# VectorE's own dependent operations in the late part, ordered by drains and not by a semaphore

### What does this kernel compute?

```python
x1 = layer_norm(DN_ALPHA * x + g1 * (mixed @ w['w_o']), w['ln1_g'], w['ln1_b'])
h2 = x1 * (1 + sc2) + sh2
q = (h2 @ wq).reshape(n, PEER_HEADS, 2, PEER_HALF)          # 8 heads, 2 halves of 128
s1 = jnp.einsum('thc,nc->thn', q[:, :, 0], keys1)           # 128 keys each
s2 = jnp.einsum('thc,nc->thn', q[:, :, 1], keys2)
t1, i1 = lax.top_k(s1, 16)
t2, i2 = lax.top_k(s2, 16)
cand_s = (t1[..., :, None] + t2[..., None, :]).reshape(n, 8, 256)
cand_i = (i1[..., :, None] * 128 + i2[..., None, :]).reshape(n, 8, 256)
top_s, pos = lax.top_k(cand_s, 16)
idx = jnp.take_along_axis(cand_i, pos, axis=-1)
gate = jax.nn.softmax(top_s, axis=-1)
act = jax.nn.gelu(jnp.einsum('td,thkd->thk', h2, u_tab[idx]))
ffn = jnp.einsum('thk,thkd->td', gate * act, v_tab[idx])
y = layer_norm(DN_ALPHA * x1 + g2 * ffn, w['ln2_g'], w['ln2_b'])
```

### What was edited?

`done` no longer waits for a count of `vector_step`: it issues a drain on VectorE, which holds what follows until the operations issued before it have finished. The operations that `tick` wrapped raise no semaphore any more. All places where `done` is called stay where they were, between a `yield` and the dependent operation. `link` keeps its semaphore, and so do signals to other engines. The remaining hunks do the same in the rest of `choose`, `gelu_last`, the sample gates and columns, and `output`.

```diff
--- before.py
+++ after.py
@@ -2438,10 +2438,9 @@
 
 
             norms = [0]
-            tick = link.tick
-
-            def done(n):
-                dve.wait_ge(vector_step, n)
+
+            def done():
+                dve.drain()
 
@@ -2467,29 +2466,29 @@
                 link(ins, signal=x2_used, at=t + 1)
                 yield
                 for u in range(2):
-                    k = tick(nc.vector.bn_stats(stats[0:n, 6 * u:6 * u + 6], x[:, 512 * u:512 * (u + 1)]))
+                    nc.vector.bn_stats(stats[0:n, 6 * u:6 * u + 6], x[:, 512 * u:512 * (u + 1)])
                     yield
-                done(k)
+                done()
                 norms[0] += 1
                 at = norms[0]
                 nc.vector.bn_aggr(stats[0:n, 12:14], stats[0:n, 0:12]).then_inc(var_ready, 1)
                 yield
                 dve.wait_ge(root_ready, at)
-                k = tick(nc.vector.reciprocal(stats[0:n, 15:16], stats[0:n, 14:15]))
-                yield
-                done(k)
-                k = tick(ts(x, x, stats[0:n, 12:13], stats[0:n, 15:16], SUB, MUL))
-                yield
-                done(k)
-                k = tick(tt(x, x, ln[0:n, 0, :], MUL))
-                yield
-                done(k)
-                k = tick(tt(x, x, ln[0:n, 1, :], ADD))
-                yield
-                done(k)
-                k = tick(tt(h2[0:n, t, :], x, bc[0:n, 2, :], MUL))
-                yield
-                done(k)
+                nc.vector.reciprocal(stats[0:n, 15:16], stats[0:n, 14:15])
+                yield
+                done()
+                ts(x, x, stats[0:n, 12:13], stats[0:n, 15:16], SUB, MUL)
+                yield
+                done()
+                tt(x, x, ln[0:n, 0, :], MUL)
+                yield
+                done()
+                tt(x, x, ln[0:n, 1, :], ADD)
+                yield
+                done()
+                tt(h2[0:n, t, :], x, bc[0:n, 2, :], MUL)
+                yield
+                done()
                 link(tt(h2[0:n, t, :], h2[0:n, t, :], bc[0:n, 1, :], ADD), signal=h2_ready, at=t + 1)
                 yield
 
@@ -2560,70 +2559,70 @@
                 src = src[0:m, 256 * h:256 * (h + 1)].rearrange("p (e n) -> p e n", e=2)
                 best, at, whole, low = t1v[0:m], ti[0:m], cand[0:m], halves[0:m]
                 for e in range(2):
-                    n = tick(nc.vector.max(best[:, e, 0:8], src[:, e, :]))
-                yield
-                done(n)
+                    nc.vector.max(best[:, e, 0:8], src[:, e, :])
+                yield
+                done()
                 for e in range(2):
-                    tick(nc.vector.max_index(at[:, e, 0:8], best[:, e, 0:8], src[:, e, :]))
+                    nc.vector.max_index(at[:, e, 0:8], best[:, e, 0:8], src[:, e, :])
                 yield
                 for e in range(2):
-                    n = tick(nc.vector.match_replace(low[:, e, :], best[:, e, 0:8], src[:, e, :], LOW))
-                yield
-                done(n)
+                    nc.vector.match_replace(low[:, e, :], best[:, e, 0:8], src[:, e, :], LOW)
+                yield
+                done()
                 for e in range(2):
-                    n = tick(nc.vector.max(best[:, e, 8:16], low[:, e, :]))
-                yield
-                done(n)
+                    nc.vector.max(best[:, e, 8:16], low[:, e, :])
+                yield
+                done()
                 for e in range(2):
-                    n = tick(nc.vector.max_index(at[:, e, 8:16], best[:, e, 8:16], low[:, e, :]))
-                yield
-                done(n)
+                    nc.vector.max_index(at[:, e, 8:16], best[:, e, 8:16], low[:, e, :])
+                yield
+                done()
                 square, cube = [m, TOP, TOP], [m, 2, TOP, TOP]
-                n = tick(tt(whole.rearrange("p (i j) -> p i j", i=TOP), along(best[:, 0, :], square, 2),
-                            along(best[:, 1, :], square, 1), ADD))
-                tick(nc.vector.tensor_copy(tif[0:m], at))
...
                     return
                 tt(coef[:, t, part], cv, cv[:, 0:1].to_broadcast([P, TOP]), SUB).then_inc(gate_ready, 1)
-                n = tick(stt(ids, posf[:, 0, :], float(KEYS), posf[:, 1, :], MUL, ADD))
-                yield
-                done(n)
+                stt(ids, posf[:, 0, :], float(KEYS), posf[:, 1, :], MUL, ADD)
+                yield
+                done()
@@ -2646,13 +2645,13 @@
 
                 gate_t = coef[:, n // PH, TOP * (n % PH):TOP * (n % PH + 1)]
                 dve.wait_ge(gate_exps, n + 1)
-                k = tick(red(ssum[:, 0:1], gate_t, AX.X, ADD))
-                yield
-                done(k)
-                k = tick(nc.vector.reciprocal(ssum[:, 0:1], ssum[:, 0:1]))
-                yield
-                done(k)
-                tick(tt(gate_t, gate_t, ssum[:, 0:1].to_broadcast([P, TOP]), MUL))
+                red(ssum[:, 0:1], gate_t, AX.X, ADD)
+                yield
+                done()
+                nc.vector.reciprocal(ssum[:, 0:1], ssum[:, 0:1])
+                yield
+                done()
+                tt(gate_t, gate_t, ssum[:, 0:1].to_broadcast([P, TOP]), MUL)
                 yield
 
             def gelu_of(n):
@@ -2668,12 +2667,12 @@
                 if n % PH == PH - 1:
                     for u in range(2):
                         dve.sem_inc(bank_free[JOB[f"wide{n // PH}_{u}"][0]], 1)
-                k = tick(tt(y, x, x, MUL))
-                yield
-                done(k)
-                k = tick(ts(y, y, 0.044715, 1.0, MUL, ADD))
-                yield
-                done(k)
+                tt(y, x, x, MUL)
+                yield
+                done()
+                ts(y, y, 0.044715, 1.0, MUL, ADD)
+                yield
+                done()
                 tt(y, y, x, MUL).then_inc(gelu_arg, 1)
                 yield
 
...
@@ -2786,27 +2785,27 @@
                         link(tt(h2[0:n, t, part], bank(job)[0:n, :], g, MUL), job=job)
                     yield
                 x = h2[0:n, t, :]
-                k = tick(stt(x, x1[:, t, :] if t < NT else x1_s, ALPHA, x, MUL, ADD))
-                yield
-                done(k)
+                stt(x, x1[:, t, :] if t < NT else x1_s, ALPHA, x, MUL, ADD)
+                yield
+                done()
                 for u in range(2):
-                    k = tick(nc.vector.bn_stats(stats[0:n, 6 * u:6 * u + 6], x[:, 512 * u:512 * (u + 1)]))
+                    nc.vector.bn_stats(stats[0:n, 6 * u:6 * u + 6], x[:, 512 * u:512 * (u + 1)])
                     yield
-                done(k)
...
```

More of the change, by code:

```diff
@@ L2579, in choose @@
                 yield
-                done(n)
+                done()
                 square, cube = [m, TOP, TOP], [m, 2, TOP, TOP]
-                n = tick(tt(whole.rearrange("p (i j) -> p i j", i=TOP), along(best[:, 0, :], square, 2),
-                            along(best[:, 1, :], square, 1), ADD))
-                tick(nc.vector.tensor_copy(tif[0:m], at))
+                tt(whole.rearrange("p (i j) -> p i j", i=TOP), along(best[:, 0, :], square, 2),
+                            along(best[:, 1, :], square, 1), ADD)
@@ L2585, in choose @@
+                nc.vector.tensor_copy(tif[0:m], at)
                 yield
-                done(n)
-                n = tick(nc.vector.max(cv[0:m, 0:8], whole))
+                done()
+                nc.vector.max(cv[0:m, 0:8], whole)
                 yield
-                done(n)
-                tick(nc.vector.max_index(cp[0:m, 0:8], cv[0:m, 0:8], whole))
-                n = tick(nc.vector.match_replace(spare[0:m], cv[0:m, 0:8], whole, LOW))
+                done()
+                nc.vector.max_index(cp[0:m, 0:8], cv[0:m, 0:8], whole)
@@ L2592, in choose @@
+                nc.vector.match_replace(spare[0:m], cv[0:m, 0:8], whole, LOW)
                 yield
-                done(n)
-                n = tick(nc.vector.max(cv[0:m, 8:16], spare[0:m]))
+                done()
+                nc.vector.max(cv[0:m, 8:16], spare[0:m])
                 yield
-                done(n)
-                n = tick(nc.vector.max_index(cp[0:m, 8:16], cv[0:m, 8:16], spare[0:m]))
+                done()
+                nc.vector.max_index(cp[0:m, 8:16], cv[0:m, 8:16], spare[0:m])
@@ L2598, in choose @@
                 yield
-                done(n)
-                tick(ts(pos[0:m, 0, :].bitcast(U32), cp[0:m], 4, None, ALU.logical_shift_right))
-                n = tick(ts(pos[0:m, 1, :].bitcast(U32), cp[0:m], TOP - 1, None, ALU.bitwise_and))
+                done()
+                ts(pos[0:m, 0, :].bitcast(U32), cp[0:m], 4, None, ALU.logical_shift_right)
+                ts(pos[0:m, 1, :].bitcast(U32), cp[0:m], TOP - 1, None, ALU.bitwise_and)
                 yield
-                done(n)
@@ L2604, in choose @@
-                n = tick(nc.vector.tensor_copy(posf[0:m], pos[0:m].bitcast(U32)))
+                done()
```

(47 more changed lines are left out.)

### What does the profiler show before the change?

The page is one execution under the profiler, slowest core; times in us unless marked ns, Lnnn a source line. Parts: engine busy times, 40 slices in busy tenths (PEclk is TensorE's granted clock), DMA queues, the critical chain, the costliest instruction groups (busy, mean ns, idle before and its releaser), DMA issues.

```text
span 2401.3 us, 32030 instructions
## 1 busy us (share of the span) xinstructions
PE 2029.8 (85%) x10334; PEld 842.7 (35%) x10334; DVE 1668.0 (69%) x3942; ACT 300.4 (13%) x655; POOL 1273.8 (53%) x1559
## 2 busy tenths in 40 slices
PE   5999999988879997888888779999777777777677
PEld 4444444443445676633233213333111111111111
DVE  3799798874554438867667786756787988677753
ACT  2112222232012112111100010101000000000000
POOL 0343232223433323566666666766676777777774
PEclk8999999989998998999999999999999999999999
DMA  8776776588667664999999999999999999999996
GB/s 301 240 258 229 224 243 222 195 305 278 217 203 238 230 218 176 374 407 405 402 403 406 405 357 406 401 403 409 411 409 354 373 409 409 409 409 407 410 409 274
DMA packets 264363, 794.63 MB, mean 331 GB/s; under 512 B 33296, under 2 KB 64756, under 8 KB 263576
## 3 DMA queue, kind: packets, MB, share of 16 engines
q0 software_dynamic: 191008, 680.63, 74.7%
q1 hardware_dynamic: 73216, 112.20, 13.4%
HBM read 781.60 MB, written 11.11 MB: 330 GB/s over the span
## 4 chain that ended last, share of the span: by engine, by line
DMA 20%; POOL 17%; PE 8%; issue 7%; DVE 7%; ACT 0%; PEldq 0%; POOLq 0%; ACTq 0%; DVEq 0%; PEld 0%
DMA arena<-in_peer_v,arena 18%; POOL arena L986 17%; PE banks L1632 5%; DVE arena L2864 3%; DMA arena<-in_peer_u,arena 2%; PE banks L1011 1%; PE banks L1606 1%; PE banks L1583 0%; PE banks L1663 0%; ACT L1946 0%; DVE arena L2807 0%; PE banks L1648 0%; DVE arena L2810 0%; DVE arena L2567 0%; DVE arena L2570 0%
## 5 line engine op out<-in xcount | busy, mean ns | idle before, releaser
L1632 PE MATMUL banks<-arena 128*32 128x512 f32 x2048 | 933.2, 607 | 251.3 <-DMA arena<-in_peer_v,arena 247.4
L2864 DVE CUSTOM_DVE_ANT_0 arena<-arena,banks 128x1024 f32<-128x1024 f32 x496 | 602.3, 1216 | 299.7 <-DMA arena<-in_peer_u,arena 295.4
L986 POOL DMA_INDIRECT arena<-in_peer_u,arena x520 | 500.5, 963 | 268.7 <-issue 143.0
L986 POOL DMA_INDIRECT arena<-in_peer_v,arena x520 | 496.3, 954 | 240.4 <-issue 132.6
L1632 PEld LDWEIGHTS banks<-arena 128*32 128x32 f32 x2048 | 182.9, 110 | 917.0 <-DMA arena<-in_peer_v,arena 520.0
L1011 PE MATMUL banks<-arena 128*128 128x128 f32 (+6 forms) x1512 | 376.3, 405 | 6.6 <-DVE arena L2195 2.7
L968 POOL DMA_DIRECT2D arena<-in_cache_k x256 | 137.4, 537 | 328.5 <-issue 208.0
L1700 ACT ACTIVATE arena<-banks 128x512 f32<-128x512 f32 (+12 forms) x360 | 154.3, 429 | 1221.7 <-PE banks L1663 348.6
L1011 PEld LDWEIGHTS banks<-arena 128*128 128x128 f32 (+2 forms) x1512 | 234.6, 190 | 150.3 <-issue 136.0
L968 POOL DMA_DIRECT2D arena<-in_cache_v x256 | 137.3, 536 | 260.1 <-issue 154.2
L2131 DVE TENSOR_TENSOR arena<-arena 128x512 f32<-128x512 f32 x256 | 175.4, 685 | 36.7 <-DMA arena<-scratch_queries 19.2
(11 more groups left out here) (301 smaller groups left out, 1628.2 us busy)
## 6 DMA issues: line engine op xcount, KB each, us to landing
arena<-in_cache_k POOLq DMA_DIRECT2D x256, 256.0 KB, 3.8
arena<-in_cache_v POOLq DMA_DIRECT2D x256, 256.0 KB, 4.2
arena<-in_w_ada SPq DMA_DIRECT2D x12, 2048.0 KB, 13.2
arena<-in_w_in SPq DMA_DIRECT2D x10, 2048.0 KB, 11.0
arena<-in_peer_wq SPq DMA_DIRECT2D x16, 1024.0 KB, 17.3
arena<-in_peer_u,arena POOLq DMA_INDIRECT x520, 12.3
arena<-in_peer_v,arena POOLq DMA_INDIRECT x520, 12.4
scratch_gates<-arena SPq DMA_DIRECT2D x16, 256.0 KB, 2.5
```

Of the source, the lines that this page charges most:

```text
L986: nc.gpsimd.indirect_dma_start(gathered[:, j, :], None, tables[kind[0]][:, :], OFF(ap=index, axis=0)).then_inc(row_in[j], 16)
L1632: ins = mm(acc[u][32 * j:32 * (j + 1), :], spread[:, n % 2, b, :], gathered_row(("v", t, x))[:, 512 * u:512 * (u + 1)], start=x < 4, stop= ...
L2864: release(nc.vector.tensor_tensor_reduce(out=row, in0=row, in1=h2[:, t, :] if x < WIDE_AT else h2_wide, scale=1.0, scalar=0.0, op0=MUL, op ...
```

### How fast was the old version?

| what | value |
|---|---|
| median of 3 runs | 2403.45 us (2400.01 to 2406.59) |
| the profiled execution's own time | 2402.92 us |
| its span | 2401.3 us |
| PE busy | 2029.8 us, 85% of the span |
| VectorE (DVE) busy | 1668.0 us, 69%, 3942 instructions |
| GpSimd (POOL) busy | 1273.8 us, 53% |
| software queue of DMA | 680.63 MB, 74.7% of 16 engines' span |
| dot products, L2864, 496 of the form with PSUM | 602.3 us busy, 1216 ns each, 299.7 us idle ahead of them |

### What did the forecast say?

DMA was taken to bound most of the time from about 940 us, hiding nearly all of 47 us of added VectorE time. About 5 us in 130 us of full VectorE stretches, nothing at adjacent operations, gave 2408 us, range 2402 to 2420.

### Did it help?

Change in run time: +0.47%.

The changed kernel takes 2415.97 us (median of 10 runs, 2411.84 to 2421.01) against 2403.77 us for the kernel before in the same comparison (10 runs, 2400.01 to 2411.41). The ratio is 1.0047, with a 95% interval of 1.0033 to 1.0061: about 11 us slower. The profiled execution is one of the slower ones, with a span of 2417.4 us; its 16 us over the profiled execution of before must not be read as the size of the effect.

What follows compares the result with a forecast made beforehand.

Steps and rivals of the forecast that it cites:

- The DMA sets the pace over most of the late part: From about 940 us on, DMA mostly sets the pace (share 1.03, 2000 to 2330 us); nearly all 47 us of drains hidden.
- The loss shows in the stretches where VectorE is full: Short stretches, about 130 us in all, VectorE busy 19.3 of 20 us: 45 to 50 losses of 0.11 us, about 5 us.
- Where operations are adjacent, a drain costs what the semaphore cost: Dependent operations side by side, also in first tiles and tail: a drain leaves about the semaphore's 0.04 us gap, adding nothing.
- A drain behind a dot product costs 0.11 us: Half of about 850 drains: each loses 0.07 us overlap, adds a gap like 0.04 us; 425 x 0.11 = 47 us VectorE time.
- The rival: a drain leaves a shorter gap than the semaphore's round trip: Full stretches shrink a little, the dot product's tail is no loss; about 2400 us, no slower; chances: faster 0.05, same 0.55.

### Why the forecast came out as it did, and where it missed

The forecast was 2408 us, 2402 to 2420, with "the same" likelier than "slower"; 2415.97 us were measured, 0.47% over the kernel before. The direction held, the size was less than half of it: the forecast was about 4 us over the kernel before, the measured excess is about 11 us. The time lies inside the range.

The main cause: the 851 drains add some 77 us to VectorE's occupied time in the late part (from the first changed operation, at about 900 us, to the end), and most of it fits into VectorE's idle time. About 11 us do not, in places where VectorE, and not the gathers' DMA, sets the pace. A head iteration is one of the 32 rounds of the loop, with 16 dot products in each. Drains only in the lead-in (what runs ahead of the first dot product), the tail behind the last one and the 14 head iterations with little VectorE idle time gave the whole loss (ratio 1.0046, 2417.24 against 2406.06 us). Drains only in the other 18 iterations cost VectorE nearly as much (41 against 46 us) and the kernel 0.10%, with an interval that includes nothing at all. No operation became slower: VectorE's operations last 1847.3 us in sum before and 1847.9 after, and a gathered row of u landed after 12.3 and 12.2 us (medians).

- *The DMA sets the pace over most of the late part, and VectorE's idle time takes up the drains there.* This held. Six iterations with a DMA share of 1.03 take 273.75 us before and 274.28 us after, though VectorE is busy 5.3 us more in them and the 126 drains there cost it 14 us in all (66 x 0.175 + 60 x 0.04). DMA share is the mean busy share of the 16 DMA engines. The idle time before the dot products fell from 299.7 to 233.8 us.
- *The loss shows in the stretches where VectorE is full.* This held in kind. Iteration 10 grew from 50.3 to 53.7 us and iterations 20 and 21 from 92.2 to 96.8 us. Iterations 22 to 24, with VectorE busy 108 of 124 us, did not grow (124.3 to 123.3 us): the DMA share is 1.03 there. The places that grew were more than the 130 us that the forecast allowed: beside these three iterations (142 us), iteration 0 grew by 2.0 us, iteration 28 by 1.8 us and the lead-in by 1.9 us. Against this, iterations 2, 13 and 29 made up 1.5, 2.0 and 2.4 us, which the forecast did not count on.
- *Where operations are adjacent, a drain costs what the semaphore cost, so nothing is added.* This is the step that failed. The start of the dependent operation moves by 0.04 us at 482 of 514 such places (from 0.034 to 0.074 us behind the end of the last one), and by 0.13 us or more at the other 32, where the semaphore's count had let a later operation overlap. They are the only kind in the lead-in and the tail, where nothing else hides them (1.9 and 0.4 us more). Drains at these places alone made the kernel 0.23% slower, some 5.5 us, which is about the part of the loss that the sum left out.
- *A drain behind a dot product costs 0.11 us.* The mechanism held: the old wait had long been met and was free, and the drain waits for the dot product that happens to run. The unit was too small: it measures 0.175 us, as the drain gives up 0.08 us of overlap and then leaves a gap of 0.09 us (974.43 + 0.08 to 974.60), not of 0.04. Its number was too large, 337 and not 425. The product, 59 us, is near the forecast 47 us. Drains at these places alone cost 0.27% in one comparison and 0.12% in another, 3 to 6.5 us, against the forecast 5 us. That this came so near is partly luck: iterations 0, 10, 20, 21 and 28, where they made the kernel longer, hold 58 of these drains, 10 us at 0.175 us each, against 45 to 50 at 0.11, and idle time and the iterations behind took part of it back.
- *The rival: a drain leaves a shorter gap than the semaphore's round trip.* Nothing of it shows. No kind of hand-over became shorter with a drain.

The Trainium skill, "VectorE: DVE Perf Modes", section "The DRAIN you can't avoid", says of eight chained copies that a semaphore after each of them "costs nothing extra here". This case's rows point the other way for its own operations: an operation that waits for its neighbour's semaphore starts 0.04 us after the neighbour's end (900.87 + 1.23 to 902.14), one that waits for nothing 0.09 us before it (920.61 + 0.43 to 920.95). By these rows, which are of different operations, waiting for the semaphore costs about 0.13 us here, an estimate, and a drain about 0.04 us more. No run here took the semaphores out of one and the same chain; for this kernel the rows decide.

What stays open: how the 11 us divide between the two kinds of hand-over more closely than half and half, give or take 3 us, and why iterations 20 and 21 grow by 4.6 us with all drains, but by 0.9 us with the adjacent ones alone and 1.3 us with the others alone (one execution each). Part of the answer is that the idle time there can be used up once: VectorE waited 5.2 us for gathered rows in these two iterations before, 2.6 and 2.1 us with one kind of drain each, and 0.5 us with both. Some 2 us of the growth stay unexplained by this.

### What carries over to other kernels?

A wait for a semaphore's count names the one operation that is needed; a drain waits for everything issued so far. Where independent work is interleaved between producer and consumer, the count is free and the drain takes back the overlap that the interleaving was for. To price a change of a few hundredths of a microsecond repeated hundreds of times, count each kind of place in the program's order, multiply, and then split the sum by place: where another engine or the DMA sets the pace it vanishes, and where nothing else hides it (here the lead-in) it counts whole. In the full stretches it counts only in part: 45.7 us of VectorE's time in the full places cost this kernel about 11 us. A high busy share does not tell the two apart; whether the gathers wait for the engine does (GpSimd waited 18.3 us for dot products in iterations 20 and 21, which grew, and 0.3 us in iterations 22 to 24, which did not).

### What did the runs show of the hardware?

- A drain on VectorE holds the next operation until about 0.07 us after the end of the last one (906.53 + 1.23 to 907.83); the semaphore wait does so until 0.04 us after it.
- If the last operation ahead of a drain raises a semaphore itself, the gap is longer: 0.092 us instead of 0.074. So an adjacent hand-over is 0.058 us dearer than with the semaphore alone where the semaphore is still raised, and 0.04 us where it is not (1.32 against 1.30 us start to start). Behind a dot product the gap is 0.092 us with and without the producer's semaphore, as the dot product raises one of its own.
- A delay of VectorE in a full stretch is partly made up soon after: with drains only behind dot products, iterations 10 and 11 ran 2.5 and 1.3 us longer than before and iteration 13 ran 1.9 us shorter, at a ring of twelve gathered rows. That the rows already in the ring are what allows this is likely, but was not tested.
